# A two-layer generator trunk: the opening of the first layer reordered, and the second and third expert selections spread over the first head's dot products

### Which function is being tuned?

```python
lat_mod = jnp.split(silu(c) @ mod_w[l] + mod_b[l], 6)          # ctx_mod likewise, from c_ctx
h_lat = modulate(rmsnorm(x, mix_norm[l]), lat_mod[0], lat_mod[1])
o_ctx, o_lat = mixer(h_ctx, h_lat, ...)                        # layer 0: 16 heads of width 64; layer 1: latent attention
x = x + lat_mod[2] * o_lat
x = x + lat_mod[5] * peer_ffn(modulate(rmsnorm(x, ffn_norm[l]), lat_mod[3], lat_mod[4]), ...)
...
def block(hb):                                                 # 128 tokens at a time
    q = (hb @ w_query).reshape(128, 8, 2, 128)
    s = einsum('thpk,hpnk->thpn', q, sub_keys)                 # 2 x 128 scores a head
    s_top, i_top = lax.top_k(s, 16)
    cand = s_top[:, :, 0, :, None] + s_top[:, :, 1, None, :]   # 256 sums a head
    best, pos = lax.top_k(cand, 16)
    expert = take_along_axis(cand_idx, pos)                    # 16 of 16384 experts
    g = softmax(best)
    u, v = expert_u[expert], expert_v[expert]                  # rows of 1024 numbers
    a = gelu(einsum('td,thkd->thk', hb, u))
    return einsum('thk,thkd->td', g * a, v)
```

### What was edited?

- In the opening only four modulation halves (parts 2 and 3) are multiplied during the projections, each one place ahead of the head norms; both halves of part 4 go into attention, two products a unit. The context's shift and scale move to memory of their own (`mod_ctx`, over row buffers 9 and 10), so that the keys are loaded at once.
- Tile 3 is mixed in four column chunks: two right after tile 2, two after the first head's scores. Its gate, norm and scaling on VectorE (`mix_tile(3)`) come after the first selection.
- The second and third selections, in both layers, are spread over the first head's 16 dot products (`FIRST_AT`); their scores and exponentials move with them. `("lp", 1)` gets a weight slot in place of arena memory, and the ticks of the latent norms and turns (`TURN_AT`) move.

```diff
 ROW_FREE_AT = (0,) * 11 + (156,) * 3 + (46,) * 2
 V_LATER = 12
 IDX_BUFS, G_BUFS = 4, 3
+FIRST_AT = ((0,), (1,), (2, 3), (4, 5), (6, 7, 8, 9), (10,), (11, 12), (13, 14, 15, 16))
 CHOOSE_AT = ((0,), (1,), (2,), (3,), (4,), (5,), (6,), (7,), (8, 9), (10,), (11,), (12,), (13, 14), (15, 16))
 
 
...
         mod_acc = view(arena, 16384, 2, 2, 512)
         bias_acc4 = view(arena, 18432, D)
         gain0 = view(arena, 19456, D)
+        mod_ctx = view(arena, 9216, 2, D)
         arena_weights = {("query", 0, 0): 0, ("query", 0, 1): 2048, ("query", 0, 2): 4096,
-                         ("lp", 0): 6144, ("lp", 1): 8192,
+                         ("lp", 0): 6144,
                          ("query", 1, 0): 5888, ("query", 1, 1): 7936}
...
+        SUMS0_AT = {1: 3, 9: 4}
         SUM1_AT = {6: 3, 11: 4}
 
...
-        for t in (2, 3):
-            plan(("out", 0, t), "dve")
+        plan(("out", 0, 2), "dve")
         plan(("hT2", 0, 2), "act")
...
             return 16 * (n + 1 if n < 4 else n + 12)
 
         def experts_pool(pool, layer):
-            if layer == 0:
-                wait_h(pool, "hT2", 0, 3)
-            else:
+            if layer:
                 pool.wait_ge(keys_scored, 32)
             pool.dma_start(keysT, a["keysT"][layer]).then_inc(keys_in, 16)
             for kind, e in gathers[layer]:
                         wait_filled(pool, ("query", 0, 1))
                     elif r < 6:
                         wait_filled(pool, ("query", 0, 2))
-                    elif r < 8:
+                    elif r < 9:
                         wait_filled(pool, ("lp", 0))
                     elif r < 11:
-                        wait_filled(pool, ("lp", 1))
+                        wait_h(pool, "hT2", 0, 3)
                     elif r < 14:
                         pool.wait_ge(pv_done, 48)
...
             last = ("hT2", layer, (3, 1)[layer])
             for k in range(3):
                 empty_query(k)
+                if layer == 0 and k == 1:
+                    exp_best(0)
             if layer == 0:
-                for c in range(2):
-                    empty_lp(c)
+                empty_lp(0)
+                root("hT2", 0, 3)
+                empty_lp(1)
             empty(act, last, hTk[:, :, last[2] * P:(last[2] + 1) * P],
                   buffer(last)[:, :].rearrange("p (k t) -> p k t", t=P))
-            exp_best(first)
+            if layer:
+                exp_best(first)
             empty_query(3)
             if layer == 0:
                 empty_lp(2)
-            exp_best(first + 1)
             if layer == 0:
                 act.drain()
                 for c in range(3):
                             diags(s - 1, 1, range(6, 8))
                     if step == 8:
                         gelu(s, 0)
-                    if step == 9 and s + 2 in HEADS[layer]:
+                    if s == first and step == 5:
+                        exp_best(s + 1)
+                    if s == first and step == 13:
+                        exp_best(s + 2)
+                    if step == 9 and s > first and s + 2 in HEADS[layer]:
                         exp_best(s + 2)
                     if step == 12:
...
 
                 wait_row(pe, "v", e)
                 pe.wait_ge(diag_made, e + 1)
+                if e == 0:
+                    pe.wait_ge(x_mixed, 2)
                 if e and e % 128 == 0:
                     pe.wait_ge(y_read, e // 128)
                 r = row_of["v", e]
...
             for s in HEADS[layer]:
                 for step in range(16):
                     p = 16 * s + step
+                    if step == 0 and s == HEADS[layer][0]:
+                        score_keys(s + 2)
                     if step == 8 and s + 3 in HEADS[layer]:
                         done = sum(1 for n in range(STRIPS) if strip_at(n) <= 16 * s)
                         if done:
...
             first = HEADS[layer][0]
             for piece in range(17):
                 choose(first, piece)
-            for piece in range(17):
-                choose(first + 1, piece)
+            if layer == 0:
+                mix_tile(3)
             for s in HEADS[layer]:
                 for k in range(16):
                     dot(s, k)
                         weigh(s - 1, 1)
                     if k == 11:
                         weigh(s, 0)
-                    if s + 2 in HEADS[layer] and k >= 2:
+                    if s == first:
+                        for piece in FIRST_AT[k % 8]:
+                            choose(s + 1 + k // 8, piece)
+                    elif s + 2 in HEADS[layer] and k >= 2:
                         for piece in CHOOSE_AT[k - 2]:
                             choose(s + 2, piece)
                     side(16 * s + k)
             wait_filled(sp, ("qkT", 3, 1))
             for k in range(3):
                 load_arena(("query", 0, k), query_source(0, k))
-            for c in range(2):
-                load_arena(("lp", c), rows_of(a["even_w_in"][c], KD))
+            load_arena(("lp", 0), rows_of(a["even_w_in"][0], KD))
             load(order[n_before_arena:])
-            load([("query", 0, 3), ("lp", 2), ("lp", 3), ("sq", 0)])
+            load([("query", 0, 3), ("lp", 1), ("lp", 2), ("sq", 0), ("lp", 3)])
 
             def load_bias(n):
...
+                    act.activation(mod[:, 4 - p, at], buffer(name)[:, 0:512], ACT.Copy)
+                    act.activation(mod_ctx[:, 4 - p, at], buffer(name)[:, 512:1024], ACT.Copy).then_inc(act_emptied, 1)
 
             def square_heads(c):
                 for t in range(LAT_TILES):
...
                     act.drain()
                     act.activation(chunk_stats(1, c, slice(2, 4)), chunk_stats(0, c, slice(2, 4)), ACT.Sqrt,
                                    bias=eps[:, :], scale=1.0 / HD).then_inc(root_made, 1)
-                if 0 < c < QK_CHUNKS:
-                    p, half = mod_half(c - 1)
-                    empty_modsum(p, half, mod_places[p])
+                if 0 < c < QK_CHUNKS - 1:
+                    empty_modsum(*mod_half(c - 1))
             for t in (2, 3):
                 name = ("qkT", t, 0)
...
                                        chunk(("out", layer, c))[:, k, :], start=(k == 0), stop=(k == KD - 1))
                 mm.then_inc(filled, 1)
 
+            def mix_third(c):
+
+                for k in range(KD):
+                    mm = pe.matmul(ps_o[:, c * WCOLS:(c + 1) * WCOLS], hTk[:, k, 3 * P:4 * P],
+                                   chunk(("out", 0, c))[:, k, :], start=(k == 0), stop=(k == KD - 1))
+                return mm
+
             def turn_rows():
 
...
 
                 wait_emptied(pe, ("OT", layer, second))
                 mix(layer, first)
-                mix(layer, second)
-                if layer == 1:
+                if layer == 0:
+                    mix_third(2)
+                    mix_third(3)
+                else:
+                    mix(layer, second)
                     mod_sum1(5)
                 turn_h("hT2", layer, (first,))
                 wait_emptied(pe, ("hT2", layer, first))
                 if layer == 1:
                     pe.wait_ge(mod1_row, STRIPS)
                 score(32 * layer)
+                if layer == 0:
+                    mix_third(0)
+                    mix_third(1).then_inc(out3_filled, 1)
                 query(2)
                 score(32 * layer + 1)
                 if layer == 0:
                     project(("lp", 1), 0)
                 turn_h("hT2", layer, (second,))
                 query(3)
-                score(32 * layer + 2)
                 if layer == 0:
                     project(("lp", 2), 0)
...
                 for n in range(len(units)):
                     shift(n)
                     if layer == 0:
-                        mod_product(4, 1, n // 2, n % 2)
-                        if n == 2 * KD - 1:
-                            dve.drain()
-                            mod_bias(4, 1)
+                        half, k = divmod(n, KD)
+                        mod_product(4, half, k, 0)
+                        mod_product(4, half, k, 1)
+                        dve.drain()
+                        if k == KD - 1:
+                            mod_bias(4, half)
                     if layer == 1:
...
 
             def to_experts(layer):
 
-                for n, t in enumerate(mixed_tiles[layer]):
-                    name = ("out", layer, t)
-                    wait_filled(dve, name)
-                    if n == 0:
-                        wait_mod(dve, f"gate{layer}")
+                def mix_tile(t):
                     y = gated if layer else h[:, t, :]
                     who = gate[:, t // LAT_TILES, :]
-                    dve.tensor_tensor(y, buffer(name)[:, :], who, ALU.mult).then_inc(dve_emptied, 1)
+                    if t == 3:
+                        dve.wait_ge(out3_filled, 1)
+                        dve.tensor_tensor(y, ps_o[:, :], who, ALU.mult)
+                    else:
```

(66 more changed lines are left out.)

### What did one profiled run look like?

The page is one execution under the profiler, slowest core; times in us unless marked ns, Lnnn a source line. Parts: engine busy times, 40 slices in busy tenths (PEclk is TensorE's granted clock), DMA queues, the critical chain, the costliest instruction groups (busy, mean ns, idle before and its releaser), DMA issues.

```text
span 2646.5 us, 24219 instructions
## 1 busy us (share of the span) xinstructions
PE 2239.3 (85%) x6987; PEld 1137.4 (43%) x6987; DVE 1640.6 (62%) x3973; ACT 654.2 (25%) x1694; POOL 1584.9 (60%) x1556
## 2 busy tenths in 40 slices
PE   7798699999998888988878987879948888877777
PEld 3577355555453433443323532244734434322222
DVE  3845866677767666656657665427576666666653
ACT  2241323344412212211113121124212121222111
POOL 0001576677777766777766777600057777767775
PEclk8899799999999999999999999989979999999999
DMA  6634799999999999999999999933479999999997
GB/s 245 223 144 155 255 411 401 377 388 384 364 411 410 410 410 407 401 410 409 410 410 378 409 409 409 408 134 136 150 256 403 409 410 410 410 409 407 405 406 305
DMA packets 240787, 932.80 MB, mean 352 GB/s; under 512 B 27407, under 2 KB 27791, under 8 KB 226575
## 3 DMA queue, kind: packets, MB, share of 16 engines
q0 software_dynamic: 222320, 810.30, 77.8%
q1 hardware_dynamic: 18336, 120.96, 11.8%
HBM read 930.07 MB, written 1.08 MB: 352 GB/s over the span
## 4 chain that ended last, share of the span: by engine, by line
PE 37%; DMA 28%; POOL 20%; issue 8%; DVE 4%; ACT 1%; DVEq 1%; ACTq 0%; SPq 0%; POOLq 0%
DMA arena<-in_peer_v,weights 24%; POOL arena L579 20%; PE ps_o L791 18%; DMA arena<-in_peer_u,weights 3%; PE w L812 3%; PE w L1606 2%; PE w L1585 1%; PE w L1594 1%; PE ps_o L1674 1%; PE w L1813 1%; PE w L1558 1%; PE w L765 1%; DVEq L1897 1%; DVE arena L1856 1%; PE ps_s L828 1%
## 5 line engine op out<-in xcount | busy, mean ns | idle before, releaser
L791 PE MATMUL ps_o<-arena,weights 128*128 128x512 f32 x3072 | 1504.4, 618 | 294.7 <-DMA arena<-in_peer_v,weights 242.9
L1056 DVE CUSTOM_DVE_ANT_0 arena<-arena,h 128x1024 f32<-128x1024 f32 x768 | 940.2, 1226 | 673.5 <-DMA arena<-in_peer_u,weights 665.5
L579 POOL DMA_INDIRECT arena<-in_peer_u,weights x768 | 789.8, 1028 | 412.9 <-issue 218.1
L791 PEld LDWEIGHTS ps_o<-arena,weights 128*128 128x128 f32 x3072 | 551.3, 193 | 1038.7 <-DMA arena<-in_peer_v,weights 537.2
L579 POOL DMA_INDIRECT arena<-in_peer_v,weights x768 | 788.1, 1026 | 298.7 <-issue 148.3
L615 ACT ACTIVATE weights<-ident,weights 128x128 f32<-128x128 f32 x768 | 244.2, 390 | 811.9 <-DVE weights L1064 728.7
L812 PEld LDWEIGHTS w<-hT,weights 128*128 128x128 f32 x768 | 134.7, 192 | 90.9 <-issue 83.3
L812 PE MATMUL w<-hT,weights 128*128 128x256 f32 (+1 forms) x768 | 173.6, 349 | 0.0
L607 ACT ACTIVATE weights<-weights 128x8 f32<-128x8 f32 x96 | 20.0, 208 | 573.3 <-DVE weights L1056 573.1
L557 POOL DMA_DIRECT2D mod<-in_keysT x2 | 1.1, 546 | 216.3 <-DVE h L1921 216.3
L607 ACT ACT_TABLE_LOAD x55 | 70.6, 1283 | 1.0
(11 more groups left out here) (225 smaller groups left out, 1878.8 us busy)
## 6 DMA issues: line engine op xcount, KB each, us to landing
weights<-in_peer_w_query SPq DMA_DIRECT2D x27, 1024.0 KB, 8.1
weights<-in_mod_rows_w SPq DMA_DIRECT2D x12, 1024.0 KB, 5.1
arena<-in_peer_u,weights POOLq DMA_INDIRECT x768, 11.7
arena<-in_peer_v,weights POOLq DMA_INDIRECT x768, 11.7
mod<-in_mod_strips_w SPq DMA_DIRECT2D x12, 1024.0 KB, 8.0
weights<-in_mod_last_w SPq DMA_DIRECT2D x12, 1024.0 KB, 4.9
weights<-in_even_w_in SPq DMA_DIRECT2D x10, 1024.0 KB, 5.0
weights<-in_mod_cols_w SPq DMA_DIRECT2D x8, 1024.0 KB, 12.7
```

Source lines behind the costliest of these rows:

```text
L579: pool.indirect_dma_start(rows[:, r, :], None, a["peer_u"] if kind == "u" else a["peer_v"], bass.IndirectOffsetOnAxis(ap=idx[:, s % IDX_BU ...
L791: mm = pe.matmul(ps_o[:, b * 512:(b + 1) * 512], diag[:, e % HALF, :], rows[:, r, b * 512:(b + 1) * 512], start=(e % 128 == 0), stop=(e % ...
L1056: dve.tensor_tensor_reduce(out=u, in0=u, in1=h[:, tile_of(s), :], scale=1.0, scalar=0.0, op0=ALU.mult, op1=ALU.add, accum_out=dots[:, half ...
```

### How long did it take before?

| | before |
|---|---|
| median of 3 runs | 2647.77 us |
| profiled execution: time, span | 2648.68 us, 2646.5 us |
| busy in the span | TensorE 2239.3 us (85%), VectorE 1640.6 (62%), GpSimd 1584.9 (60%), ScalarE 654.2 (25%) |
| DMA, the whole span | 932.80 MB, 352 GB/s |
| DMA, 200 to 250, 250 to 300 and 300 to 350 us | 142, 199 and 359 GB/s |
| DMA, 350 to 425 us | 410 to 412 GB/s |
| VectorE busy, 50 to 100 and 250 to 300 us | 37.92 and 44.54 of 50 us |
| gathers: count, median from issue to landing | 768 of u and 768 of v, 11.7 us |
| chain that ended last, by share | TensorE 37%, DMA 28%, GpSimd 20%, issue 8%, VectorE 4% |

### Did it help?

The kernel now needs 0.56% less time.

The changed kernel takes 2633.64 us (median of 6 runs, 2629.71 to 2639.19) against 2648.47 us of the kernel before (median of 6, 2644.21 to 2653.54). The ratio is 0.9944, 95% interval 0.9930 to 0.9957: some 15 us faster, where 27 were forecast.

The account below looks back on a forecast made before the run. VectorE bounds the projections, a chain the stretch from mixing on, then the gather stream. Opening 6, mixing 10 and first sum 15 us make 31, less 4 in the second layer: 27 us earlier, 2621 us, range 2606 to 2635.

Parts of the forecast that it names:

- time won before the stream is full stays won: From about 300 us the gathers move some 410 GB/s, so time won before then should stay won to the end.
- The opening: Projections and attention: one modulation half (12.6 us) leaves the projections, TensorE and ScalarE allow perhaps 10 us; 6 us sooner net.
- The 4 us given back in attention: Attention takes the moved half: 0.72 us a unit is idle and 0.75 is added, so 4 us are lost.
- Mixing tile 3 in parts and loading the keys early: Before the first indices: half of 13.8 us and 3 us for the keys leave the path, 10 us sooner.
- The wait for an exponential: After the first indices in layer 0: VectorE's 13.4 us wait for an exponential, ahead of the second selection, was to go.
- The start of the dots: First head, layer 0: dots start once rows land, some 11 us after the indices rather than 24.7, 13 us sooner.
- The first sum: First weighted sum: 15 us won after the indices, about 10 of second selection added and as much removed; 31 us together.
- Layer 1: The second layer's selection is spread too, but the old order hid the rows' landing behind it: a loss of 4 us.

### Why was the prediction right in direction and size only in part?

**The main cause.** The change wins its time mainly by letting TensorE's first weighted sum of v rows start 17.4 us sooner (297.4 us before, 280.0 after), and the largest single part of that is two latent norms, about 5 us each on VectorE, that no longer stand ahead of it. The first sum waits for VectorE's twelfth dot of the first head, behind which the first weights are made, and for everything queued ahead of that dot: in the old kernel, the changed one and six variants of them that were timed the sum starts 0.7 us after those weights. From the first sum on, v rows give their buffers free and the gathers come to run without a break; gather 100 (counted from 0) follows the first sum by 118 to 125 us in all eight kernels, but the first gather by 170 to 190. With the ticks of the latent norms and turns as the only change, the old kernel took 2640.5 us against 2649.6, ratio 0.9969 (0.9957 to 0.9981), and its first sum came at 288.2 us. The changed kernel with those ticks put back took 2647.0 us, ratio 0.9987 (0.9974 to 0.9999). The whole change has 0.9944 (0.9930 to 0.9957). The moved norms and the spread selections also need each other: by the ratios the norms alone give 8.2 us and the rest alone 3.4, together 14.8, since with early norms VectorE waits 14.0 us for ScalarE's roots in the middle of the dots. What stays open is whether an earlier first sum helps because the stream fills sooner or because TensorE's own work starts sooner; no run here separates the two.

**That time won before the stream is full stays won: right, but not one for one.** Of 17.4 us at the first sum 12.5 were left at gather 200 (573.4 us before, 560.9 after), 10.3 at the last of layer 0. A part went back at once: the two norms moved behind the twelfth dot had to be done there, GpSimd waited 5.2 and 3.8 us behind them, and the second head's first dot starts only 4.4 us sooner than before (300.53 against 304.95 us). The step that failed is that 31 us at the first sum were carried through to the end of layer 0 whole. Nor is the stage after it the stream's alone: it moves 410 to 412 GB/s between 350 and 425 us of the kernel before, as the prediction had it, but 366 to 390 between 450 and 650 us, where TensorE is busy all the time.

**The opening, forecast 6 us sooner: it came to 3.1.** VectorE ended its norms 9.9 us sooner. The step that failed is that TensorE's and ScalarE's work would allow 10 us: attention began only 4.8 us sooner (131.4 against 136.2 us), as the last projection's weights share four slots with the modulation weights, and TensorE waited 7.1 us for them. The 4 us given back in attention were mis-sized as well (45.7 us from its first reduction to its last scaling before, 47.3 after: 1.6).

**Mixing tile 3 in parts and loading the keys early, forecast 10 us to the first indices: right to the number (37.0 us from mixing tile 2 to the first gather became 27.0), and worth less than it looks.** With tile 3 mixed whole again the indices came 6.8 us later and the kernel took 2633.2 us, no more than the changed one. VectorE's wait for tile 3's root, behind the first latent projection on ScalarE, took up the difference (6.14 us became 0.36). What failed is the step from "first indices sooner" to "first sum sooner".

**The wait for an exponential, forecast gone: it moved.** The wait for the first head's went; the second head's stood behind the third latent projection and three chunks of squares, and VectorE waited 10.3 us for it after eight dots. With that exponential put ahead of the projection the kernel took 2629.3 us, ratio 0.9927 (0.9914 to 0.9941), and the first sum came 4.5 us sooner; the intervals overlap. In those 10.3 us VectorE made no dot, although the gather of the next dot's row had been issued at 234.5 us. The Trainium skill says in "PSUM — Partial Sum Buffer", "Engine vs sequencer instructions", that the queues of ScalarE, VectorE and GpSimd are strictly first in, first out; the trace agrees, both with this wait and with tile 3's root, for which VectorE waited 6.1 us while ScalarE came to it behind the copy of the first latent projection.

**The start of the dots, forecast 11 us after the indices, came at 13.1 us, but not for the reason given.** The reason given was that rows take that long to land, but the median of 11.7 us is that of the whole run. In layer 1, where the first dot waits for nothing but its row, it starts 4.3 us after the first gather. In layer 0 it was tile 3's mixing and its wait that came last.

**The first sum, forecast 31 us sooner, came 17.4 sooner.** Of that, 15 us were to be won between the first indices and the first sum, and this is the term that was mis-sized most: 60.6 us became 56.4, a gain of 4.2. The moved exponential's wait of 10.3 us, which the sum put at nothing, ate most of it; with that wait out of the way the stretch was 51.3 us. The norms that move behind the twelfth dot were counted rightly at 10 us, but as something that merely cancels the second selection. The spreading of that selection paid for itself too: with the selection ahead of the dots again VectorE waited 12.7 us for the same exponential before any dot, the first sum was at 287.0 us, 7 us later, and the kernel took 2639.6 us, ratio 0.9964 (0.9950 to 0.9977).

**Layer 1, forecast 4 us slower, was 3 us faster.** The prediction reasoned that the old order hid the rows' landing behind the second selection and the new one would lay it bare. The step that failed is the price of that: the landing takes 4.3 us there, the selection 11, so the first dot moved from 11.3 to 4.3 us after the first gather; the first sum did not (32.8 before, 33.4 after), but the layer's gathers took 682.4 us instead of 685.6, and 685.5 with the selection put back. Each of these is one profile, but the profiles of all five kernels with the spreading have 682.4 to 683.5 us and those of the three without it 685.5 to 685.8. Which row buffer or index it is that comes free sooner was not isolated.

**The range, 2606 to 2635 us, holds the time near its upper end.** The errors of the opening, of the wait and of the carry-through went one way, the sign of layer 1 the other. That the range held is partly luck: the time is 1.4 us inside its edge, the gain is 15 us where 27 were forecast, and with the loss of 4 us in layer 1 in place of the 3.2 won it would have been some 2641 us.

### What carries over to other kernels?

When a stream of transfers is the long part, find the event that first lets it run full, here the first weighted sum and the v buffers it gives free, and list all that the in-order queues put ahead of it; work of a few microseconds that has no hurry, such as the latent norms, is worth more there than a shorter chain to the stream's first transfer. Before a saved chain is added to a sum, look at the next wait for another engine: if that engine reaches its instruction at the same time in either order, the saving ends there. A load that shares its slot with the work that was pulled forward can become the next wait, as the last projection's weights did here (7.1 us).

### What did the runs show of the hardware that was not expected?

- A 512 KB gather issued with no other gather under way was in use 4.3 us later (layer 1, changed kernel), while the median over all gathers is 11.7 us from issue to landing.
- The full stream moved 410 GB/s in this kernel on one core, over 100 us and more at a time (800 to 1000, 2000 to 2200 us). The Trainium skill, "DMA: Bandwidth & Descriptors", "Where 436 GB/s comes from", puts the HBM side of a core at some 358 GB/s for such transfers; the trace is above that, and the measurement decides. The same page's section "Bandwidth" has 425 GB/s for 16 MB with the pair's other core idle, and the 410 here are nearer to that.
- Profiles drift against each other inside the full stream: the changed kernel with five modulation halves in its projections is 6.3 us ahead of the one before at gathers 100 and 200 and 11.1 at gather 300, although nothing that the two kernels do differently lies there. A difference of some 5 us between two profiles late in layer 0 is therefore no measure of a change; the timed medians are.
